# Experts in chunks of 1024 inner columns, with token rows and expert outputs passed through DRAM

## The diff under test

The gate and up matrices of an expert are now read in three chunks of 1024 inner columns and one of 512, so that a slot holds two rows of 1024 columns for each partition (4 KB each) and not four of 512 (2 KB each). The gate and up results take two PSUM banks each. After the routing, GpSimd writes every token's row twice into a DRAM buffer, at the block of its expert (indirect DMA); blocks beyond those rows were filled with zeros during the dense stage. Each next expert's 128 rows are fetched by a plain DMA into `passing` and transposed by 8 matmuls with the identity (`turn_x`). The output of each of the first 7 experts is copied to `passing` and stored in the block of its rows; during the last expert GpSimd gathers from there the two rows of every token, and VectorE adds them to `h`, weighted. Only the first expert's rows are still collected by `gather`, and only the last expert's outputs go back by matmuls. The core of the diff:

```diff
+    PIECES = F_EXP // BANK
+    ITEM = 6 * PIECES
+    WIDE = 2 * BANK
...
+        rows = nc.dram_tensor("expert_rows", [BLOCKS, 2, P, D], F32, kind="Internal").ap()
+        rows_flat = rows.rearrange("b s p n -> (b s p) n")
...
+                def wide(w, pair, c):
+                    src = w[0, of(expert), pair * 2 * P:(pair + 1) * 2 * P, c * WIDE:(c + 1) * WIDE]
+                    experts_load(i, two_k, src.rearrange("o (k p) n -> p (o k) n", p=P), it)
...
+            def fetch_x(expert, half):
+                src = rows[bass.ds(expert, 1), half, :, :].rearrange("o p n -> p (o n)")
+                sp.dma_start(passing, src).then_inc(x_fetched, 16)
...
+                    dst = rows[bass.ds(block, 1), half, :, :].rearrange("o p (c n) -> p (o c) n", n=NT * P)
+                    sp.dma_start(dst, zeros.to_broadcast([P, D // (NT * P), NT * P])).then_inc(rows_zeroed, 16)
...
+                    clear_rows(2 * r + u)
...
+            def item_loads(it):
+                for i in range(FETCH, ITEM):
                     item_load(i, it, it)
-                for i in range(DEEP):
+                for i in range(STORE):
                     item_load(i, it + 1, it + 1)
-            for i in range(DEEP, ITEM):
+                sp.wait_ge(y_copied, 2 * it + 2)
+                dst = rows[bass.ds(it, 1), 0, :, :].rearrange("o p n -> p (o n)")
+                sp.dma_start(dst, passing).then_inc(y_stored, 16)
+                for i in range(STORE, FETCH):
+                    item_load(i, it + 1, it + 1)
+
+            with sp.Fori(0, E - 2) as it:
+                item_loads(it)
...
+            pool.wait_ge(rows_zeroed, 16 * 2 * BLOCKS)
+            pool.wait_ge(rows_found, 1)
+            for t in range(NT):
+                for k in range(2):
+                    place = bass.IndirectOffsetOnAxis(to_row[:, 2 * t + k:2 * t + k + 1], 0)
+                    pool.indirect_dma_start(rows_flat, place, hn[:, t, :], None).then_inc(rows_written, 16)
+
+            pool.wait_ge(lo_ready, MOE_BASE + ITEM * (E - 1) + (ITEM - DEEP) + 2)
+            pool.wait_ge(y_stored, 16 * (E - 1))
+            pool.wait_ge(rows_found, 2)
+            for t in range(NT):
+                for k in range(2):
+                    place = bass.IndirectOffsetOnAxis(from_row[:, 2 * t + k:2 * t + k + 1], 0)
+                    pool.indirect_dma_start(back[:, 2 * t + k, :], None, rows_flat, place).then_inc(back_loaded, 16)
+
...
+                splits(3, 6)
+
+                act.wait_ge(rows_written, 16 * 2 * NT)
+                silu(0)
+                splits(6, 12)
+                hT_high(0)
+                splits(12, 14)
+                silu(1)
+                splits(14, 24)
+                hT_high(1)
+                splits(24, 26)
+                silu(2)
+                splits(26, 35)
+                hT_high(2)
+                splits(35, 36)
+                silu(3)
+                splits(36, 40)
+                hT_high(3)
+                splits(40, 41)
                 if ahead:
...
+                    if ahead:
+                        act.activation(passing[:, cols], pY[d][:, :], ACT.Copy).then_inc(y_copied, 1)
+                    else:
+                        act.activation(y_hi[:, cols], pY[d][:, :], ACT.Copy).then_inc(yhi_ready, 1)
...
+                dve.wait_ge(rows_zeroed, 16 * 2 * BLOCKS)
...
+                step(*[dve.tensor_tensor(own[:, 2 * t + k, :], oh[:, 2 * t + k, :], tab[:, 0:E, RANK + t], ALU.mult)
+                       for t in range(NT) for k in range(TOP_K)])
+                step(dve.tensor_reduce(rank_of, own, AX.X, ALU.add))
+                step(dve.scalar_tensor_tensor(out=pairs(row_of), in0=first_two, scalar=2.0 * P, in1=pairs(rank_of),
+                                              op0=ALU.mult, op1=ALU.add))
+                dve.tensor_copy(to_row, row_of).then_inc(rows_found, 1)
+                step(dve.tensor_scalar(pairs(here), first_two, E - 1.5, None, ALU.is_lt))
+                step(dve.scalar_tensor_tensor(out=moved, in0=rank_of, scalar=float(P), in1=here, op0=ALU.is_lt,
+                                              op1=ALU.mult))
+                step(dve.scalar_tensor_tensor(out=here, in0=row_of, scalar=-NOWHERE, in1=moved, op0=ALU.add,
+                                              op1=ALU.mult))
+                step(dve.tensor_scalar(moved, here, NOWHERE, None, ALU.add))
+                dve.tensor_copy(from_row, moved).then_inc(rows_found, 1)
+                step(dve.tensor_copy(gate_of[:, :, :], rt[:, 2:4, :]))
...
+                    dve.wait_ge(back_loaded, 16 * 2 * NT)
+                    for k in range(2):
+                        if k == 1:
+                            dve.wait_ge(back_added, NT)
                         for t in range(NT):
...
+                            dve.scalar_tensor_tensor(out=h[:, t, :], in0=back[:, 2 * t + k, :],
+                                                     scalar=gate_of[:, k, t:t + 1], in1=h[:, t, :],
+                                                     op0=ALU.mult, op1=ALU.add).then_inc(back_added, 1)
+                    dve.wait_ge(back_added, 2 * NT)
...
+            def turn_x(g):
+                pe.wait_ge(x_fetched, 16 * g)
+                for q in range(2):
+                    for k in range(4):
+                        cols = slice((4 * q + k) * P, (4 * q + k + 1) * P)
+                        last = pe.transpose(X_BANK[q][:, k * P:(k + 1) * P], passing[:, cols], ident[:, :])
+                    last.then_inc(gathered, 1)
...
+                def wide_slots(i0, pairs, dst):
+                    for j in pairs:
+                        pe.wait_ge(lo_ready, B + i0 + j + 1 + ITEM * it)
+                        for kk in range(2):
+                            for d in range(2):
+                                cols = slice(d * BANK, (d + 1) * BANK)
+                                k = 2 * j + kk
+                                last = token_product(dst[d][:, :], 0, k, lambda s: two_k(s)[:, kk, cols], B + i0 + j,
+                                                     k == 0, k == KT - 1)
+                        last.then_inc(slots_used, 1)
...
                 for c in range(CHUNKS):
                     n0 = chunk_slot(c)
+                    pe.wait_ge(silu_ready, H0 + 2 * c + PIECES * it)
                     if c == 0:
                         pe.wait_ge(gxlo_ready, 2 * it + 1)
-                    pe.wait_ge(silu_ready, H0 + c + CHUNKS * it)
-                    up_half(n0, 0, pG)
-                    if c >= 1:
+                        wide_slots(n0, (0, 1), G_BANK)
+                        pe.wait_ge(gxlo_ready, 2 * it + 2)
+                        wide_slots(n0, (2, 3), G_BANK)
+                    elif c < CHUNKS - 1:
+                        wide_slots(n0, (0, 1), G_BANK)
                         turn_h(c - 1)
-                    if c == 1:
-                        for t in range(NT):
-                            last = pe.transpose(pS[1][:, t * P:(t + 1) * P], pick[:, t, :], ident[:, :])
-                        last.then_inc(pick_turned, 1)
-                    if c == 0:
-                        pe.wait_ge(gxlo_ready, 2 * it + 2)
-                    up_half(n0 + 1, 4, pG)
-                    pe.wait_ge(hmul_ready, H0 + c + CHUNKS * it)
-                    up_half(n0 + 2, 0, pU)
-                    up_half(n0 + 3, 4, pU)
-                    if c >= 1:
-                        down(n0 + 4, c - 1)
+                        wide_slots(n0, (2, 3), G_BANK)
+                    else:
+                        edge_slot(n0, 0, pG)
+                        turn_h(c - 1)
+                        edge_slot(n0 + 1, 4, pG)
+                    pe.wait_ge(hmul_ready, H0 + 2 * c + PIECES * it)
+                    if c < CHUNKS - 1:
+                        wide_slots(n0 + 4, range(4), U_BANK)
+                    else:
+                        edge_slot(n0 + 2, 0, pU)
+                        edge_slot(n0 + 3, 4, pU)
+                    if c in (1, 2):
+                        down(n0 + 8, c - 1, range(4))
+                down(EDGE + 4, 2, (0, 1))
                 turn_h(CHUNKS - 1)
-                pe.wait_ge(pickT_ready, it + 1)
-
                 if ahead:
-                    gather(it + 2, halves=[0])
-                down(chunk_slot(CHUNKS), CHUNKS - 1)
+                    turn_x(it + 1)
+                else:
+                    pe.wait_ge(pick_ready, turn + 2)
+                    for t in range(NT):
+                        last = pe.transpose(X_BANK[0][:, t * P:(t + 1) * P], pick[:, t, :], ident[:, :])
+                    last.then_inc(pick_turned, 1)
+                down(EDGE + 4, 2, (2, 3))
+                down(EDGE + 8, 3, (0, 1))
                 if ahead:
-                    gather(it + 2, halves=[1])
-
-                for c in range(2):
-                    pe.wait_ge(ylo_ready, c + 1 + 2 * it)
+                    return
+
+                pe.wait_ge(pickT_ready, turn + 1)
```

(196 more changed lines are left out.)

195 lines of the change are left out of this document (91 added, 104 removed).

## The computation

```python
logits = (h @ router_w).astype(jnp.float32)
top_v, top_i = lax.top_k(logits, TOP_K)
gates = jax.nn.softmax(top_v, axis=-1)
combine = jnp.sum(jax.nn.one_hot(top_i, N_EXPERTS, dtype=jnp.float32) * gates[..., None], axis=-2)
...
for e in range(N_EXPERTS):
    out = out + combine[..., e:e + 1] * swiglu(h, wg[e], wu[e], wd[e])
```

## The kernel as it stood

| | before |
|---|---|
| time, median of 3 (lowest to highest) | 1386.29 us (1386.11 to 1386.45) |
| profiled execution: its time / its span | 1386.13 / 1384.4 us |
| TensorE busy (matmuls) | 1365.0 us, 99% |
| TensorE weight loads busy | 1162.2 us, 84% |
| VectorE busy | 1094.2 us, 79% |
| ScalarE busy | 900.1 us, 65% |
| moved by DMA | 420.68 MB, mean 304 GB/s |
| granted TensorE clock, mean | 0.998 |
| chain that ended last | TensorE 97%, VectorE 1%, DMA 1%, issue 1% |

### One profiled run, no edit

The page is one execution under the profiler, slowest core; times in us unless marked ns, Lnnn a source line. Parts: engine busy times, 40 slices in busy tenths (PEclk is TensorE's granted clock), DMA queues, the critical chain, the costliest instruction groups (busy, mean ns, idle before and its releaser), DMA issues.

```text
span 1384.4 us, 18962 instructions
## 1 busy us (share of the span) xinstructions
PE 1365.0 (99%) x7056; PEld 1162.2 (84%) x7056; DVE 1094.2 (79%) x813; ACT 900.1 (65%) x685; POOL 10.4 (1%) x27
## 2 busy tenths in 40 slices
PE   8999999999999999999999999999999999999996
PEld 7989999979888888888888888888888888888885
DVE  5584444455788888888888888888898888888886
ACT  5354444353567777777777777777777777776774
POOL 1000000000000000000000000000000000000000
PEclk9999999999999999999999999999999999999999
DMA  9846555543989999998999999899989989998940
GB/s 335 278 140 211 184 186 191 188 132 116 371 315 372 375 336 349 370 385 315 371 373 336 350 367 375 322 363 372 380 316 373 373 314 368 373 379 313 376 183 32
DMA packets 195702, 420.68 MB, mean 304 GB/s; under 512 B 6848, under 2 KB 41920, under 8 KB 195664
## 3 DMA queue, kind: packets, MB, share of 16 engines
q1 hardware_dynamic: 194800, 418.01, 84.1%
q0 software_dynamic: 864, 2.15, 0.5%
HBM read 419.09 MB, written 1.05 MB: 303 GB/s over the span
## 4 chain that ended last, share of the span: by engine, by line
PE 97%; DVE 1%; DMA 1%; issue 1%; ACT 0%; DVEq 0%; SPq 0%
PE pU L977 9%; PE pU L979 9%; PE pU L978 9%; PE pG L977 9%; PE pG L979 9%; PE pG L978 9%; PE pY L977 8%; PE pY L979 8%; PE pY L978 8%; PE pS L977 3%; PE pS L978 3%; PE pS L979 3%; PE pS L1231 2%; PE pS L1185 1%; PE pU L1185 1%; DMA raw<-in_w_in_dram 1%
## 5 line engine op out<-in xcount | busy, mean ns | idle before, releaser
L638 DVE TENSOR_TENSOR w_lo<-raw,w_hi 128x2048 fp32r<-128x2048 f32 x201 | 458.1, 2290 | 151.0 <-ACT w_hi L430 151.0
L430 ACT ACTIVATE w_hi<-raw 128x2048 fp32r<-128x2048 f32 x201 | 384.7, 1915 | 146.5 <-PE pY L979 54.8
L638 DVE TENSOR_TENSOR w_lo<-late,w_hi 128x2048 fp32r<-128x2048 f32 x144 | 328.2, 2287 | 35.3 <-ACT w_hi L430 35.3
L430 ACT ACTIVATE w_hi<-late 128x2048 fp32r<-128x2048 f32 x144 | 276.1, 1917 | 73.6 <-PE pY L979 42.0
L977 PE MATMUL pG<-w_hi,xT_hi 128*128 128x512 f32 x448 | 179.2, 400 | 0.0
L977 PE MATMUL pY<-w_hi,hT_hi 128*128 128x512 f32 x448 | 175.1, 391 | 1.9 <-issue 1.5
L979 PE MATMUL pG<-w_hi,xT_lo 128*128 128x512 f32 x448 | 175.2, 391 | 0.0
L978 PE MATMUL pG<-w_lo,xT_hi 128*128 128x512 f32 x448 | 174.6, 390 | 0.0
L979 PE MATMUL pY<-w_hi,hT_lo 128*128 128x512 f32 x448 | 174.4, 389 | 0.0
L978 PE MATMUL pY<-w_lo,hT_hi 128*128 128x512 f32 x448 | 174.4, 389 | 0.0
L977 PE MATMUL pU<-w_hi,xT_hi 128*128 128x512 f32 x448 | 174.3, 389 | 0.0
(11 more groups left out here) (238 smaller groups left out, 1910.4 us busy)
## 6 DMA issues: line engine op xcount, KB each, us to landing
late<-in_moe_w_gate_dram SPq DMA_DIRECT2D x56, 1024.0 KB, 6.9
raw<-in_moe_w_up_dram SPq DMA_DIRECT2D x56, 1024.0 KB, 6.6
raw<-in_moe_w_gate_dram SPq DMA_DIRECT2D x48, 1024.0 KB, 6.6
late<-in_moe_w_down_dram SPq DMA_DIRECT2D x48, 1024.0 KB, 6.4
late<-in_moe_w_up_dram SPq DMA_DIRECT2D x40, 1024.0 KB, 7.4
raw<-in_moe_w_down_dram SPq DMA_DIRECT2D x40, 1024.0 KB, 7.1
late_mix<-in_moe_w_down_dram SPq DMA_DIRECT2D x24, 1024.0 KB, 6.6
raw<-in_w_in_dram SPq DMA_DIRECT2D x16, 1024.0 KB, 7.1
```

The lines of the kernel that those rows point to most:

```text
L430: act.activation(slot_hi(n), slot_raw(n), ACT.Copy).then_inc(hi_ready, 1)
L638: dve.tensor_tensor(slot_lo(n), slot_raw(n), slot_hi(n).bitcast(F32), ALU.subtract).then_inc(lo_ready, 1)
```

## Timing with the edit

The kernel now needs 1.6% less time.

| | before | after |
|---|---|---|
| median | 1386.37 us (1386.11 to 1388.28, 4 runs) | 1365.09 us |
| ratio after / before | | 0.984, 95% interval 0.982 to 0.9859 |
| profiled execution: span | 1384.4 us | 1363.9 us |

The median after is that of four executions: three lie between 1363.48 and 1365.69 us, and the fourth, at 2243.26 us with a mean granted clock of 0.556, is left out of the ratio. The change saves 1.6%.

What follows compares the result with a forecast made beforehand. TensorE was taken as the bound in the experts' stage, so what leaves its queue counts. 1386 us less a net 33 us plus 5 us of costs gave about 1357 us; likeliest 1356 us, between 1349 and 1367 us.

Steps and rivals of the forecast that it cites:

- one-time costs: Routing arithmetic 2.5 us, scattered-row wait up to 3, weighted additions about 1, paired silus and transposes 1; entered as 5 us.
- Net saving of about 33 us on TensorE: Experts' stage: gathers 27.4 us and scatters 12.6 us removed; 1.5 us of `pick` and 8 us of row transposes added.
- 1 us in all for what the paired silus and transposes take of ScalarE's slack: In each wide chunk, paired silus and paired transposes take ScalarE's slack; 1 us allowed in all.
- 2.5 us for the routing arithmetic: About a dozen small VectorE operations stand ahead of the first expert's low part: estimated +2.5 us.
- Up to 3 us for the scattered rows: Before the first silu, the wait for the scattered rows may cost up to 3 us.
- About 1 us for the weighted additions near the end: Near the kernel's end, the four weighted additions may cost about 1 us.
- DMA nearly full, but absorbed: Experts' loads ask for 379 GB/s, against 358 moved and 390 at best; the 14-slot ring, loaded well ahead, absorbs this.
- The forecast's rival: Stored and fetched rows and queue order hold loads back, every expert waits 5 us or more: about 1392 us; slower 0.05.

## Looking back

### Why the prediction was right, and which of its terms was wrong

The main cause of the 1.6% is work that left TensorE's queue. TensorE was busy for 123.51 us of an expert's 123.58 us before; the change takes away the matmuls that collect the next expert's rows and those that put outputs back, and adds 8 transposes. With work of the same size put back into the changed kernel, the pass over an expert rose from 119.88 to 123.51 us and the kernel took 1391.3 us, more than the 1387.0 us of the kernel before.

The time of 1365.09 us lies in the forecast's range of 1349 to 1367 us, near its upper end, and 8 us above its sum of about 1357 us. The sum was loosely made: its one-time costs add up to between 4.5 and 7.5 us, it took 5 us, and 1386 - 33 + 5 is 1358. Its chances were wrong: it gave 0.93 to "faster" and 0.02 to "same". With a difference of under 2% counted as the same, 1.6% is "same", and times from 1359 us up, nearly half of the range, would have been so too.

Point by point:

- *Net saving of about 33 us on TensorE.* Right in size: where nothing else interferes, in the pass into the last expert, it fell from 123.57 to 118.96 us, 4.61 us, and seven times that is 32.3 us. But the forecast took every matmul that goes as time gained, and that holds only because of a part of the change that it did not price, so to that extent the hit is luck. The kernel before, with the same matmuls and the steps that go with them simply left out, had 118.15 us of work in a pass and still took 120.0 us: TensorE waited 1.85 us behind the last transposes, where half of the collecting matmuls had stood. Put back there, that half (1.8 us) cost nothing, again 120.0 us. The change moves the last transposes two slots earlier; with them moved back, a pass of the changed kernel took 121.07 us and the kernel 1376.3 us, outside the range.
- *1 us in all for what the paired silus and transposes take of ScalarE's slack.* This term failed: it looked inside the chunks and not at the border between experts. There the output's two copies, a table load of 1.28 us and a small activation hold up the next slot's high part, which the removed matmuls had covered before. It costs 0.92 us at each of six borders, 5.5 us, most of the 8 us by which the sum was too low. With ScalarE's loop written out the load is gone: the pass took 118.94 us with TensorE busy throughout, and the kernel 1358.6 us. The trace of the changed kernel has one load of 1.28 us at the head of each of 7 passes and none in the last expert, which follows outside the loop. The Trainium skill, page "ScalarE activation tables: per-element evaluation and per-set limits", section "Table sets in the compiler and the runtime", says that table loads are placed per block; the trace agrees.
- *2.5 us for the routing arithmetic.* TensorE waited 1.91 us for the first low part: the term was right in kind and size. The rest of the first expert cost another 1.9 us that the forecast did not have. Nearly all of it is clock: in the profiled execution TensorE ran at half clock for about 3 us behind that wait. With ScalarE's loop written out the same wait was followed by full clock, and that rest was 1.8 us shorter.
- *Up to 3 us for the scattered rows.* Nothing: ScalarE's first silu waited 0.88 us, and for TensorE's matmuls.
- *About 1 us for the weighted additions near the end.* Too small: four of 1.25 us each on VectorE stand ahead of the low part of the last output, and TensorE waited 1.96 us for it, against 0.16 us before. From the last product to the last addition the changed kernel took 6.4 us and the kernel before 4.0 us; the last putting back ran at half clock now, which has a share in this that no run separates. The end as a whole is only 1.44 us longer, as a wait of 1.46 us behind the last expert's last transposes is gone.
- *The first expert starts 3.0 us later, and 1.0 us of that is no part of the change.* It lies in the first 31 us of the kernel and is clock. In the profiled execution of the changed kernel the granted clock was 0.83 from 10 to 20 us, and the early transposes started at 30.60 us; in that of the kernel before it was 1.00, and they started at 29.64 us. The changed kernel with its last transposes moved back, whose early code is the same, had 1.00 there and started them at 29.60 us.
- *DMA nearly full, but absorbed.* Right: in the six passes of the loop from border to border it ran at a share of 0.99 to 1.00 and 374 to 379 GB/s, and neither TensorE nor ScalarE's rounding waited for a load there. The forecast's rival, in which each expert waits for its data, did not occur. With ScalarE's loop written out the one core moved 380 GB/s over a pass of 118.94 us. The Trainium skill, page "DMA: Bandwidth & Descriptors", section "Specifications", gives about 358 GB/s as the limit of HBM for a core, as half of the 716 GB/s of a stack; by measurement that figure did not bind this core.

### What to carry to other kernels

Where one engine is busy all the time, work taken from its queue is gained only as far as nothing used it as cover: look at what the neighbours do behind each removed instruction, and move other work into the gap. In these kernels ScalarE's table load of 1.28 us came back at the head of every pass of the loop, though written out the same passes needed none; where the engine has no slack there, write the loop out, or (not tried here) let the pass begin where it has. Rows that are needed in another order can go through DRAM while the matrix engine works, as long as the transfer lies far enough ahead; here TensorE never waited for them.

### What the runs showed of the hardware

- The table load costs 1.28 us, and the next activation followed 0.02 us behind it; the one before ended 0.02 us ahead of it. The load ahead of the first expert, where ScalarE goes from exponentials to silus, looks the same: the activation before ends at 389.13 us, the load starts at 389.14 us, and the next activation at 390.44 us. The Trainium skill, page "ScalarE: Activation LUTs", section "What ACT_TABLE_LOAD costs", adds a drain of about 1.38 us to each switch to a different set; no drain shows ahead of or behind either kind of load here.
- Over passes at a DMA share of 1.00 to 1.01 the changed kernel with ScalarE's loop written out moved 379 to 380 GB/s with rows of 4 KB, and the kernel before with work left out 367 GB/s with gate and up rows of 2 KB. Both figures are what a pass asked for (45.1 MB in 118.94 us, 44.0 MB in 120.0 us), so neither is shown to be a limit.
- TensorE's granted clock fell to the half level behind some waits of 1.85 to 1.91 us, and not behind others of the same length: behind the wait after the routing in the changed kernel (matmuls 0.43 us apart, not 0.23 us), but not behind the same wait with ScalarE's loop written out; and behind two of the seven waits in the kernel before with the collecting and putting back left out, at about 1.6 us each.
